# Order of the modulation pieces and the weights in one DMA queue, and the tiles at which the pieces are used

### What is the reference?

```python
c_act = jax.nn.silu(c)
for l in range(2):
    ada = (c_act @ w_ada[l] + b_ada[l]).reshape(B, 9, 1024)
    u = _modulate(_rmsnorm(x, norm_g[l, 0]), ada[:, 0], ada[:, 1])
    x = x + 0.5 * ada[:, 2][:, None, :] * _swiglu(u, w_ff1_up[l], w_ff1_down[l])   # 1024 -> 2 x 2816 -> 1024
    u = _modulate(_rmsnorm(x, norm_g[l, 1]), ada[:, 3], ada[:, 4])
    mix = _token_mixing(u, ...)      # q, k, v, pooled branch, gates, window attention, output projection
    x = x + ada[:, 5][:, None, :] * mix
    u = _modulate(_rmsnorm(x, norm_g[l, 2]), ada[:, 6], ada[:, 7])
    x = x + 0.5 * ada[:, 8][:, None, :] * _swiglu(u, w_ff2_up[l], w_ff2_down[l])
```

### What does the change do?

A piece was sent behind the first weight load whose slot comes free at or after the piece's turn; it is now sent ahead of that load. The points at which VectorE takes the pieces are moved: in the mixing stages one to a tile in tiles 6 to 25, and two each in 42 and 43; in stages 2 and 3 fewer in the ways down of the first three parts and seven in that of the last. In stage 0, the eight steps that compute the rotary angles go from the last way down to the end of part 1, with ScalarE's sine and cosine a part earlier, and the loads of the positions and sinks go from ScalarE's queue to GpSimd's.

```diff
--- before.py
+++ after.py
@@ -215,13 +215,13 @@
         return [(RUN_ENDS[p], 0)] * count
     if e % 3 == 1:
-        return [("M", n) for n in (*range(6, 22), 22, 22, 23, 23, 24, 24, 25, 25)]
+        return [("M", n) for n in (*range(6, 26), 42, 42, 43, 43)]
     if e == 0:
         return ([("U", 8), ("U", 9), ("U", 9)] + last_of(0, 3) + down(0, 0, 0, 2, 3) + last_of(1, 3) + down(1, 0, 1, 2, 3)
-                + last_of(2, 3) + down(2, 0, 1, 1, 2) + last_of(3, 3) + down(3, 1, 2, 2, 3, 3))
+                + last_of(2, 3) + down(2, 0, 0, 1, 2) + last_of(3, 3) + down(3, 0, 1, 2, 3, 3))
     if e in (2, 3):
-        return (last_of(0, 3) + down(0, 0, 1, 2, 3) + last_of(1, 1) + down(1, 0, 1, 2, 3) + last_of(2, 3) + down(2, 0, 2, 3)
-                + last_of(3, 3) + down(3, 1, 2, 3))
+        return (last_of(0, 2) + down(0, 0, 1, 2) + last_of(1, 3) + down(1, 1, 2) + last_of(2, 2) + down(2, 0, 1, 2)
+                + last_of(3, 2) + down(3, 0, 1, 1, 2, 2, 3, 3))
     return []
 
@@ -767,18 +767,19 @@
             def piece_after(e, a):
+
                 if a < ADA_SLOTS:
                     return 0 if e else STAGE_SLOTS - 1
                 point = POINTS[e][a - ADA_SLOTS]
                 taken = done(e, point if point[0] in ("U", "D") else (point[0], 7))
-                return next((n for n in range(len(FF_ITEMS)) if slot_free(e, n) >= taken), len(FF_ITEMS) - 1)
+                return next((n - 1 for n in range(1, len(FF_ITEMS)) if slot_free(e, n) >= taken), len(FF_ITEMS) - 1)
             def mix_slot_free(e, load):
                 return DONE_BASE[e] + (2 * load - 5 if load < STAGE_SLOTS else sum(MIX_LOADS[load - STAGE_SLOTS]) - 1) + DONE
             def piece_after_mix(e, a):
                 taken = done(e, POINTS[e][a - ADA_SLOTS][1] if a >= ADA_SLOTS else 2)
-                return next((n for n in range(len(MIX_LOADS)) if mix_slot_free(e, n) >= taken), len(MIX_LOADS) - 1)
+                return next((n - 1 for n in range(1, len(MIX_LOADS)) if mix_slot_free(e, n) >= taken), len(MIX_LOADS) - 1)
             def ff(e, up, down):
                 l = e // 3
@@ -939,6 +940,19 @@
                 for p in range(PARTS):
                     for m in range(KT):
                         low_part(e, ("D", p, m))
+                    if e == 0 and p == 0:
+                        positions_load()
+
+            def positions_load():
+                pool.wait_ge(t_lo_ready, 4)
+                pool.dma_start(pos_i[:, :], positions[0].partition_broadcast(P)).then_inc(late_in, 16)
+                with nc.allow_non_contiguous_dma(reason="eight sinks"):
+                    for i in range(DEPTH):
+                        for t in range(2):
+
+                            pool.dma_start(sink_all[t * CHUNK:(t + 1) * CHUNK, i, :],
+                                          sinks[i].rearrange("(b t) -> t b", t=2)[t].partition_broadcast(CHUNK)
+                                          ).then_inc(late_in, 16)
             def window_sums(l, g):
@@ -1186,14 +1200,12 @@
                         gate_pair(e, end)
                     if m == (0 if final else 2):
                         round_h(e, end)
-                    if e == 0 and p == 1 and m == 2:
-                        positions_load()
-                    if e == 0 and final and m == 3:
+                    if e == 0 and p == 2 and m == 3:
                         act.wait_ge(setup_step, DEPTH + 8)
                         nc.scalar.activation(sin_t[:, :], angle[:, :], ACT.Sin).then_inc(act_step, 1)
                         nc.scalar.activation(cos_t[:, :], angle[:, :], ACT.Sin, scale=0.5).then_inc(act_step, 1)
                     if final and after:
-                        if m == (1 if e else 4):
+                        if m == 1:
                             root_ready(e + 1)
                         square_tile(e + 1, m)
@@ -1203,17 +1215,6 @@
                     for j in run:
                         pair(e, p, j, run)
                     down(e, p, run[-1])
-
-            def positions_load():
-                act.wait_ge(t_lo_ready, 4)
-                act.dma_start(pos_i[:, :], positions[0].partition_broadcast(P)).then_inc(late_in, 16)
-                with nc.allow_non_contiguous_dma(reason="eight sinks"):
-                    for i in range(DEPTH):
-                        for t in range(2):
-
-                            act.dma_start(sink_all[t * CHUNK:(t + 1) * CHUNK, i, :],
-                                          sinks[i].rearrange("(b t) -> t b", t=2)[t].partition_broadcast(CHUNK)
-                                          ).then_inc(late_in, 16)
             def attend(l, a):
@@ -1797,6 +1798,9 @@
                 elif again:
                     low_h(e, j - 1)
                 pieces(e, (j, 0))
+                if e == 0 and j == RUN_ENDS[1]:
+                    for n in range(8):
+                        angle_step(n)
             def down(e, p, end):
                 l, i, final = e // 3, e % 3, p == PARTS - 1
@@ -1830,10 +1834,7 @@
                         low_part(e + 1, first_tile(e + 1, 0))
                     if ahead and m == KT - 2:
                         low_part(e + 1, first_tile(e + 1, 2))
-                    if e == 0 and final and m < 2:
-                        for step in range(4 * m, 4 * m + 4):
-                            angle_step(step)
-                    if e == 0 and final and m == 5:
+                    if e == 0 and final and m == 2:
                         angles_done()
             def ff(e):
```

### What did one profiled run look like?

How to read it: one execution, slowest core, us unless ns; L and a number is a source line. 1 busy time by engine, 2 the same in 40 slices (tenths; PEclk the granted TensorE clock), 3 DMA queues, 4 the chain that set the end, 5 groups by cost and what they waited for, 6 DMA issues and landing times.

```text
span 2015.6 us, 32068 instructions
## 1 busy us (share of the span) xinstructions
PE 1960.3 (97%) x12511; PEld 1755.6 (87%) x12511; DVE 1463.1 (73%) x2245; ACT 854.4 (42%) x1502; POOL 271.7 (13%) x172
## 2 busy tenths in 40 slices
PE   9999999999989999999999999999999999999999
PEld 7889989887778989998888999898777789899998
DVE  4896877876776868769686976966767758558572
ACT  3443535333513535335453534453343235344351
POOL 1212021201000020211201021120100000210202
PEclk9999999999999999999999999999999999999999
DMA  9454453535444344544343543533545433333332
GB/s 301 149 167 154 118 169 100 135 118 165 136 127 155 85 156 116 162 131 117 126 129 119 152 156 104 159 125 64 166 132 156 130 100 95 96 95 108 105 108 79
DMA packets 344934, 265.25 MB, mean 132 GB/s; under 512 B 50318, under 2 KB 326978, under 8 KB 344784
## 3 DMA queue, kind: packets, MB, share of 16 engines
q1 hardware_dynamic: 342960, 262.63, 43.1%
q10 hardware_dynamic: 1536, 0.46, 0.1%
q0 software_dynamic: 288, 0.11, 0.0%
HBM read 261.07 MB, written 2.10 MB: 131 GB/s over the span
## 4 chain that ended last, share of the span: by engine, by line
PE 84%; DVE 8%; ACT 3%; issue 3%; DMA 2%; SPq 1%; ACTq 0%; DVEq 0%
PE bank L2354 11%; PE bank L2356 11%; PE bank L2355 11%; PE bank L2195 10%; PE bank L2197 9%; PE bank L2196 9%; PE ps L2195 4%; PE ps L2196 4%; PE ps L2197 4%; DVE ada_acc L1552 2%; PE bank L2279 2%; PE bank L2280 1%; PE bank L2283 1%; PE ps L2356 1%; PE ps L2355 1%
## 5 line engine op out<-in xcount | busy, mean ns | idle before, releaser
L930 POOL TENSOR_TENSOR w_lo<-stage,w_hi 128x640 fp32r<-128x640 f32 (+2 forms) x130 | 244.3, 1895 | 1559.5 <-ACT w_hi L993 1521.0
L2354 PE MATMUL bank<-u_hi,w_hi 128*128 128x256 f32 x1136 | 322.8, 284 | 11.9 <-ACT w_hi L1009 11.3
L2355 PE MATMUL bank<-u_lo,w_hi 128*128 128x256 f32 x1136 | 322.1, 284 | 0.0
L993 ACT ACTIVATE w_hi<-stage 128x640 fp32r<-128x640 f32 (+3 forms) x257 | 217.4, 865 | 153.1 <-DMA stage<-in_w_pool_o 63.8
L2195 PE MATMUL bank<-u_hi,w_hi 128*128 128x512 f32 x632 | 252.5, 400 | 0.3 <-DVE prod L1655 0.3
L2197 PE MATMUL bank<-u_hi,w_lo 128*128 128x512 f32 x632 | 246.4, 390 | 0.0
L2196 PE MATMUL bank<-u_lo,w_hi 128*128 128x512 f32 x632 | 246.2, 390 | 0.0
L2356 PE MATMUL bank<-u_hi,w_lo 128*128 128x256 f32 x852 | 241.7, 284 | 0.0
L2354 PEld LDWEIGHTS bank<-u_hi,w_hi 128*128 128x128 f32 x1136 | 218.4, 192 | 16.2 <-ACT w_hi L1009 13.8
L2355 PEld LDWEIGHTS bank<-u_lo,w_hi 128*128 128x128 f32 x1136 | 218.6, 192 | 0.8
L1009 ACT ACTIVATE w_hi<-stage 128x512 fp32r<-128x512 f32 (+1 forms) x213 | 160.0, 768 | 130.4 <-PE bank L2356 42.0
(11 more groups left out here) (289 smaller groups left out, 4424.1 us busy)
## 6 DMA issues: line engine op xcount, KB each, us to landing
stage<-in_w_ff_up SPq DMA_DIRECT2D x172, 512.0 KB
ada_stage<-in_w_ada SPq DMA_DIRECT2D x80, 512.0 KB, 6.1
ada_stage_mix<-in_w_ada SPq DMA_DIRECT2D x48, 512.0 KB, 4.8
stage<-in_w_ff_down SPq DMA_DIRECT2D x24, 960.0 KB
stage<-in_w_in SPq DMA_DIRECT2D x16, 1024.0 KB
stage<-in_w_ff_down SPq DMA_DIRECT2D x16, 896.0 KB
ada_block<-in_w_ada SPq DMA_DIRECT2D x8, 1024.0 KB, 11.9
stage<-in_w_out SPq DMA_DIRECT2D x8, 1024.0 KB
```

The source lines that it names most:

```text
L930: nc.gpsimd.tensor_tensor(raw_tile(w_lo, e, key), raw_tile(stage, e, key), hi_tile(e, key), ALU.subtract).then_inc(lo_ready, 1)
L993: nc.scalar.activation(hi_tile(e, key), raw_tile(stage, e, key), ACT.Copy).then_inc(hi_ready, 1)
L2354: mm(dst, hi[:, k, :], r_hi_[:, k, :], start=(k == 0 and w in (1, 7)), stop=False, skip_group_check=True)
L2355: mm(dst, hi[:, k, :], r_lo_[:, k, :], start=False, stop=False, skip_group_check=True)
```

### How fast was the old version?

| what | value |
|---|---|
| median of 3 runs | 2016.4 us (2015.2 to 2019.59) |
| the profiled execution's own time | 2017.73 us |
| span of the profiled execution | 2015.6 us |
| granted TensorE clock, mean | 0.991 |
| TensorE busy | 1960.3 us (97%) |
| VectorE busy | 1463.1 us (73%) |
| ScalarE busy | 854.4 us (42%) |
| GpSimd busy | 271.7 us (13%) |
| TensorE idle until ScalarE's rounded up-weight (L1009) | 11.3 us in 8 waits |
| VectorE idle until a piece lands, feed-forward stages | 59.3 us in 9 waits |
| VectorE idle until a piece lands, mixing stages | 10.8 us in 6 waits |

### What was expected?

TensorE was taken to bound the kernel, 1960.3 us busy of 2015.6. Terms -4 - 3 - 3 - 0.5 + 4.5 = -6 us gave 2010.5 us, range 2005.0 to 2018.0.

### Did it help?

Run time went up by 1.0%.

| | before | changed |
|---|---|---|
| median of 3 runs | 2016.4 us | 2038.15 us (2034.23 to 2040.94) |
| ratio of the times | 1 | 1.0103, 95% interval 1.007 to 1.0135 |
| span of the profiled execution | 2015.6 us | 2039.1 us |
| granted TensorE clock, mean | 0.991 | 0.987 |
| TensorE busy | 1960.3 us | 1970.8 us |

The pages of the changed kernel's profile: busy time of each engine, and then two groups whose idle time moved (busy and mean ns, then the idle time before them and its releaser). ScalarE's rounding of a weight (L1007) had 153.1 us of idle time before it in the kernel before, and VectorE's low part (L1394) had 49.6; both now wait much longer.

A forecast was written before the change was run, and what follows sets the result against it.

The forecast's parts named there:

- the mixing stages' term: Mixing stages: late pieces are already hidden, about 0.3 us of stall, so the change gives 0.5 us there.
- 4.5 us set against the gains: Loss of 4.5 us allowed for weights that land later behind pieces held up by VectorE.
- the counter-case: Nine run starts: a queue-head piece waiting for VectorE holds the weight, 2 us more lost each, 2028.5 us; slower given 0.16.
- The 0.3 us: Mixing stages: stall of about 0.3 us taken to be left from late pieces in the kernel before.
- The sum forecast for them: Feed-forward stages: gains of 4, 3 and 3 us against 4.5 us for later weights, a gain of 5.5 us.
- Waits for the rounded up-weight at the start of runs: Run starts behind the ways down: TensorE's waits give back 4 of 6.0 us in the first stage, 3 of 5.3 elsewhere.
- The up-weight landing 2 to 4 us later: Run starts: with pieces ahead, the up-weight lands an estimated 2 to 4 us later, still sooner than the old waits allowed.
- The angle steps: End of first feed-forward stage: VectorE's eight steps leave; waits for x_t and sum of squares (2.4, 1.7, 1.7) shrink 3 us.

### Why was the prediction wrong: it priced the pieces' lateness in the mixing stages, not the weights'?

The forecast was 2010.5 us, 5.9 below the kernel before. The kernel took 2038.15, 21.75 above it, a ratio of 1.0103.

**The main cause.** In the changed kernel's mixing stages a weight stands in the queue behind pieces that wait for VectorE to free their buffers, and VectorE uses each piece only after making the low part of a weight that has to come through the same queue. Piece, weight, rounding, low part, piece is a ring, and where its turn is longer than TensorE's work it sets the pace: from 440 to 600 us TensorE got through 650 matmuls, against 714 in the kernel before. The two stages grew from 270.1 and 270.3 us to 284.4 and 286.2. With the order put back in them alone the kernel took 2003.22 us. With the order and bytes left as changed, but the piece used before the low part, it took 1993.54: cutting one edge of the ring gave 44.6 us back, while the same edit gave 3.5 us where pieces went behind the loads. That names the ring as the cause, and not the order as such, VectorE's load or the DMA's bytes. The bytes are one part of its turn: with an eighth of them a weight mostly landed in 5.2 to 5.3 us in place of 6.1 to 6.2, and the kernel took 2022.02.

**The step that failed** is the mixing stages' term: they "hide their late pieces already, about 0.3 us of stall, so they give 0.5 us". It asked what pieces that come earlier would give there, and stopped. What the weights pay for going behind them was priced only in 4.5 us set against the gains, which the counter-case placed at run starts of the feed-forward stages. The measured term is +30.2 us. The trace of before could have warned of it: the queue waited 46.4 + 12.3 us for VectorE in the first mixing stage, in waits that stood behind the weight load and so did not hold that weight.

The 0.3 us was wrong too. In the kernel before TensorE waited 6.0 us for a low part in the first mixing stage and 4.7 in the second, each time behind the last pieces of the stage, which came late. The chain of waits of that kernel shows the first (start us, us, what); between the last two rows VectorE folds the finished sum and then makes the low part:

```profile
569.18 1.29 DVE ada_acc L1552
570.49 8.33 DMA ada_stage_mix<-in_w_ada
578.85 1.30 DVE ada_acc L1552
...
586.96 0.77 PE bank L2195
```

With only the order put back, and so with the last pieces taken at tiles 42 and 43 and no longer two to a tile in 22 to 25, TensorE has no such wait left.

**The feed-forward stages.** The sum forecast for them was a gain of 5.5 us, and they gave 6.7 in the changed kernel; with the mixing stages as before the whole kernel took 2006.35, a ratio of 0.9953. So the sum held in size, but in part by luck, as its parts held less well:

- Waits for the rounded up-weight at the start of runs, forecast to give back 4 of 6.0 us in the first stage and 3 of 5.3 elsewhere. They went from 11.3 to 8.6 us over the kernel, and in the first stage from 6.0 to 7.1 (5.6 with the mixing stages as before). The gain here was taken too large.
- The up-weight landing 2 to 4 us later: right in direction. VectorE's waits for it were 10.2 us in 6 in the kernel before and are 31.4 us in 12, longest 3.8; by how much each weight landed later was not read.
- The angle steps, 3 us at the end of the first stage. The waits for x_t and the sum of squares did shrink, from 5.8 us to 1.1 in the first stage. But two of the three I had put at the wrong place: the waits for x_t, 2.4 and 1.7 us, lie before 300 us, at earlier ways down, and only the 1.7 for the sum of squares lies at the stage's end. What the angle steps gave by themselves was not measured, and so it stays open which edit brought the 5.0 us of the first stage.

**The way to the other side.** The prediction's strongest counter-case named the right mechanism, a weight held behind a piece that waits for VectorE, and put it at nine run starts of the feed-forward stages for 2 us each. There it came about once, in the first stage: the chain of waits of the changed kernel has an up-weight that goes out behind a piece at 113.31 us (before, that load began at 106.48) and takes 8.04 us to land.

```profile
112.94 0.33 SPq L837
113.31 0.46 SPq L811
113.81 8.04 DMA stage<-in_w_ff_up
```

TensorE's wait for it grew from 1.0 to 5.1 us. Elsewhere in the feed-forward stages no loss shows: stages 2 and 3 are 357.3 and 357.9 us with the mixing stages as before, against 359.5 and 360.0. The large loss came about in the stages that the counter-case left out.

**The clock's share.** Of the 23.5 us by which the span grew, 13.0 are idle time of TensorE (68.3 against 55.3) and 10.5 are busy time, with the same 12511 matmuls. The next line is the changed kernel from 440 to 600 us (busy us of TensorE, its weight loads, VectorE, ScalarE and GpSimd, then the granted clock, the DMA share and GB/s):

```profile
440.00:600.00 160.00, 143.68 (x650) 112.22 (x648) 89.89 (x172) 53.90 (x128) 9.60 (x9) 0.95 0.41 128
```

With the ring cut by the earlier use of the piece the same stretch shows more matmuls and a full clock; in the second mixing stage, from 1440 to 1600 us, it is 651 matmuls at 0.95 against 739 at 1.00:

```profile
440.00:600.00 160.00, 155.76 (x738) 123.85 (x737) 107.91 (x202) 59.25 (x136) 10.47 (x9) 1.00 0.47 140
```

Right behind TensorE's wait of 5.2 us for a low part, which ended at 591.9 us, the changed kernel's granted clock is at 0.50, the lower of its two levels of 1.2 and 2.4 GHz:

```profile
592.00:596.00 4.00, 4.00 (x10) 3.17 (x11) 3.86 (x6) 0.00 (x0) 0.00 (x0) 0.50 0.48 156
```

Over the 160 us it averages 0.95, and so part of the stalls is paid again in slower matmuls. TensorE's busy time times the mean granted clock is nearly the same in the kernel before, the changed one and the one with the ring cut (1943, 1945 and 1945 us), so the clock accounts for the busy time that was added. The Trainium skill, TensorE: Matmul & The Clock Gate, section "What's actually happening", says that "the default state is throttled, and activity releases the throttle"; the rows agree, 0.95 where TensorE had waits and 1.00 where they were gone.

Busy time is thus no measure of merit here: it rose from 1960.3 to 1970.8 us as the kernel got slower and fell to 1952.8 as it got faster. The Trainium skill, Perfetto Trace Analysis, section "Identifying the Most-Contended Engine", warns that matmul busy share is not a good measure of how close TensorE is to its roofline; the trace agrees in that the share is 97% both before and after, while the time rose by 1.0%.

**What stays open.** With the piece used before the low part, pieces ahead of the loads stand 6.2 us below pieces behind them. The waits that differ are at the end of the mixing stages: with pieces behind, VectorE waits 8.9 us in 2 for a piece and TensorE 7.9 us in 4 for the sum of squares; with pieces ahead these are none and 0.9. That the one brings about the other is not shown.

### What carries over to other kernels?

In this kernel's queue a piece that waited for its buffer held the weight behind it, which went out 0.04 us after the piece was sent (at 493.14 and at 513.02 us). So before moving a transfer ahead of a critical load, ask whether the moved transfer's buffer is freed by an engine that itself needs a load of that queue. If so there is a ring, and the chain of waits shows it as transfer, engine, engine, transfer with no matmul in between. Cutting one edge, here by letting VectorE use the piece before the work that needs the weight, can be worth more than undoing the order: from the changed kernel's 2038.15 us the one gave 44.6 us back, the other 34.9.

### What did the runs show of the hardware that was not expected?

- On a TensorE that is 97% busy, 13.0 us more of waits, none above 5.6 us, came with a mean granted clock of 0.987 in place of 0.991 and with 10.5 us more of busy time. With the ring cut the mean was 0.996.
- A 1024 KB weight behind two full pieces of 512 KB landed in 6.1 to 6.2 us in all five cases read; behind pieces of an eighth of the size it landed in 5.2 to 5.3 us in three cases of four, and in 6.4 in the fourth.
